# Aligned tensors, shorter chains, a written-out TensorE program and experts in pairs in a diffusion backbone

## The chip, the cores and the metric

The kernel runs on one core of one Trainium2 chip. The metric is the time of one execution of the program on the device, in microseconds (us); several executions are timed and their median is given. One further execution is taken with the hardware profiler; it has a time of its own, and the trace covers its span, from the first to the last instruction. The engines are called PE (TensorE, the matrix engine), DVE (VectorE), ACT (ScalarE), POOL (GpSimd) and SP (the queue that issues all transfers).

## The reference, cut to what matters

Two layers of a backbone in fp32 work on 256 latent tokens and, in layer 0, on 256 context tokens beside them (width 512 in layer 0, 256 in layer 1), with 1024 channels.

```python
for layer in range(DEPTH):                       # DEPTH = 2
    mod = s_lat @ w_ada[layer] + b_ada[layer]    # sh1, sc1, g1, sh2, sc2, g2
    u = modulate(rmsnorm(h, norm1_g[layer]), sh1, sc1)
    ...                                          # conv and mLSTM heads from one projection, then w_out
    h = h + g1 * (jnp.concatenate([y_conv, y_mlstm], axis=-1) @ w_out[layer])
    u2 = modulate(rmsnorm(h, norm2_g[layer]), sh2, sc2)
    h = h + g2 * channel_mixer(layer, u2, ...)   # layer 0: SwiGLU of 2816; layer 1: top 2 of 8 experts
    ...                                          # the same for the context tokens in layer 0
return rmsnorm(h, final_norm_g)

def swiglu(u, w1, w3, w2):
    return (jax.nn.silu(u @ w1) * (u @ w3)) @ w2
```

The experts are SwiGLUs of 1024 x 2816 each, and each token goes to two of the eight with softmax gates.

## The kernel before

**Weights.** All weights come as one stream of units of 128 x 2048 fp32 (1 MB), in halves of 512 KB. SP loads them into `raw` and, in the expert stage, into a ring of 11 halves (`raw`, `raw_more`). Each half is split for TensorE's fp32r format: ACT copies it to `whi` (line 660), DVE subtracts to get `wlo` (line 939). There are three such slots, so the split runs two units ahead of PE. Every product is three matmuls, hi x hi, hi x lo, lo x hi (`mm3`, lines 1486 to 1488). PE may use a half when `lo_ready` says so (`arrived`); it gives a unit back with `unit_used`.

**Order of work.** Each engine's program is written out by hand, with semaphores between them; a planner (`plan_fills`) numbers the fills of the eight PSUM banks by name, so that `t.full(name)`, `t.read(name)` and `t.free(name)` wait for a fill to be complete, for its reader, or for the reader of the bank's fill before.

**Opening.** PE multiplies the first four pairs of modulation units (`first_rows`, line 1579, raw fp32 weights) while the tokens arrive; ACT squares them (line 684), DVE adds the squares (line 1021), PE sums them over partitions (`norm_sum`, line 1515), ACT takes the root (line 690), DVE the reciprocal, PE spreads it (`spread_rstd`, line 1529). Between these, DVE copies row results (`first_rows` on DVE, line 1010) and PE turns them (`turn_first`, line 1589). In `norm`, for each of eight channel tiles, DVE scales (`scaled`, line 1059), ACT adds the shift and rounds (`u_hi`, line 699), DVE forms the rest (`u_lo`, line 1068).

**Feed-forward, layer 0.** Stationary: 128 x 128 pieces of weights; moving: 512 tokens of `u_hi`/`u_lo`, and for the second product of `hid_hi`/`hid_lo`.

**Router.** PE makes the tokens token-major (`utok`, eight fills, copied to `utok_hi` and `utok_lo`, line 1397), the logits and, from the choices, each token's slot in its expert (at most 128 slots a pass; a second pass would follow if one expert had more). `pick` is the one-hot matrix token x slot of each expert, `pickT` its transpose.

**Experts.** All engines loop over the eight experts. One expert has 33 units in a fixed order (`EXPERT_UNITS`): w1 and w3 in chunks of 512 hidden columns, and the w2 units of a chunk one chunk later. Here the 128 tokens of the expert (`xe_hi`, `xe_lo`, or `hT_hi`, `hT_lo`) are stationary, and 512 columns of weights are moving. `T` transposes the hidden chunk (line 2022). The next expert's tokens are gathered by matmuls with `pick` (line 1934, four fills of 4 x 128 columns, with u's hi and lo parts), after unit 29 (`NEXT_AT`). After unit 1 of the next turn (`BACK_AT`) the result y, scaled by the gates (`y_hi` on ACT, `y_lo` on DVE, line 1473), is given back to the tokens by matmuls with `pickT` (line 1954, 256 columns), and DVE adds it to h (line 1414). The last expert's y is given back after the loop, then comes the final norm and the store in two halves.

Of the kernel before, what the change touches and what calls it, by code (L numbers as in the profile page):

```python
# [13 lines left out]
P = 128  # L14
D = 1024
KT = D // P
# [9 lines left out]
NE = 8  # L26
# [56 lines left out]
BACK_AT = 1  # L83

# [125 lines left out]
def plan_fills():  # L210
# [76 lines left out]
    for i in range(4):  # L287
        f.add(f"gather {i}", 4 + i)
# [4 lines left out]
    for j, (m, c, h) in enumerate(EXPERT_UNITS):  # L293
        last = j + 1 == UPE or EXPERT_UNITS[j + 1][:2] != (m, c)
        if m != "w2" and last:
            f.add(f"{m} {c}", 2 * (c % 2) + (m == "w3"), u + j)
        if j == UPE - 1:
            f.add("y 0", 6, u + j)
            f.add("y 1", 7, u + j)
        if j == BACK_AT:  # L300
            for i in range(4):
                f.add(f"back {i}", 4 + i)
        if j in T_AT:
            f.add(f"T {T_AT[j]}", 4 + T_AT[j] % 2)
        if j == NEXT_AT:
            for i in range(4):
                f.add(f"next {i}", (5, 4, 0, 1)[i])
    per["expert"] = f.repeat(before, NE)
# [12 lines left out]
SPREAD_BANK = 7  # L321
FIRST_SPLITS = {2: 8, 3: 9, 5: 10}
# [3 lines left out]
def backbone(nc, stream, tokens, params, out):  # L326
# [5 lines left out]
    with ctx:  # L332
# [79 lines left out]
        with ExitStack() as stack:  # L412
            sb = tensors(stack)
            pick = sb("pick", [P, 2, NE + 1, P], f32r)
# [3 lines left out]
            xe_hi = sb("xe_hi", [P, KT, P], f32r)  # L418
            xe_lo = sb("xe_lo", [P, KT, P], f32r)
# [50 lines left out]
        class Counts:  # L470
# [31 lines left out]

            def full(self, name):
# [5 lines left out]
            def read(self, name, later_turns=0):  # L509

                b, n = FILLS.at[name][:2]
                return bank_read[b], self.at(bank_read[b], n + later_turns * FILLS_PER["expert"][b])
# [72 lines left out]
        UNIT_LOOP = {"expert": UPE, "pass": NE * UPE}  # L585
# [12 lines left out]
        def _(sp):  # L598
# [43 lines left out]
            sp.wait_ge(out_stored, 32)  # L642
# [3 lines left out]
        def _(act):  # L646
# [62 lines left out]
            for l in range(DEPTH):  # L709
# [136 lines left out]
                if l == 0:  # L846
                    for n, (g, c) in enumerate(FFN_STEPS):
# [6 lines left out]
                        if c < nf and c % 2:  # L854
# [14 lines left out]
            for i in range(0, 8, 2):  # L869
# [3 lines left out]
                copy(utok_hi[:, tt, 512 * half:512 * half + 512], ps[:, :]).then_inc(read_of(f"utok {i}"), 1)  # L873
# [4 lines left out]
            def gathered(name, i):  # L878
                act.wait_ge(*t.full(name))
                ps = bank_of(name)  # L880
                copy(xe_hi[:, 2 * i:2 * i + 4, :], ps[:, :].rearrange("p (k s) -> p k s", k=4)
                     ).then_inc(read_of(name), 1)

            with t.loop(passes, {**unit_loops("pass", fill_loops("pass")), y_hi_ready: NE}, 1) as i_pass:
                for i in (0, 2):
# [1308 lines left out]
```

## Time and profile before

| | us |
|---|---|
| median of 3 runs | 1765.87 (1765.12 to 1766.07) |
| the profiled execution | 1765.45 |
| its span | 1763.3 |
| PE busy in the span | 1696.7 (96%) |
| DVE busy | 1311.7 (74%) |
| ACT busy | 939.4 (53%) |
| mean granted clock of PE | 0.977 of full speed |

Busy time is the union of an engine's instructions. Matmuls are pipelined and their ends are modelled, so the spacing of their starts says more than their durations. A line number is a line of the kernel's file. "L1488" behind an arrow is who ended a wait.

### The profile page before, as it was taken

To read this page: it belongs to the slowest core of one execution; us is meant where nothing else is said; L and a number is where in the kernel's file an instruction comes from. 1 tells how busy PE (TensorE), PEld (TensorE's weight loads), DVE (VectorE), ACT (ScalarE), POOL (GpSimd) and SP (SyncE) were. 2 spreads that over 40 slices of the span, in tenths; PEclk is the share of its full clock that TensorE was granted. 3 is DMA by queue.
4 is the path that set the end of the run, shared out by engine and by line. 5 is a ranking of instruction groups with operands and counts; after the bars stand their busy time and mean duration, and the time that the engine had idled before them with its cause. 6 is when DMAs were issued, how large, how long until landed. Compare 5 with 4: busy or idle time off the path is not lost.

```text
span 1763.3 us, 25295 instructions
## 1 busy us (share of the span) xinstructions
PE 1696.7 (96%) x8420; PEld 1396.2 (79%) x8420; DVE 1311.7 (74%) x1816; ACT 939.4 (53%) x1224; POOL 41.0 (2%) x35
## 2 busy tenths in 40 slices
PE   7999999999999999899779999999999999999997
PEld 1776887788888888788678888888888888888886
DVE  3664657686666744666666989898898989899897
ACT  2443236432122222442445777787777777787775
POOL 0000000200000000100120000000000000000000
PEclk9999999999999999899987999999999999999998
DMA  7564211265555544152026989999898999999893
GB/s 286 192 208 166 81 40 49 72 210 183 180 191 191 173 157 146 60 187 90 26 71 216 382 330 364 346 329 377 304 391 301 385 325 362 351 327 378 296 396 121
DMA packets 111230, 407.42 MB, mean 231 GB/s; under 512 B 12352, under 2 KB 12352, under 8 KB 111040
## 3 DMA queue, kind: packets, MB, share of 16 engines
q1 hardware_dynamic: 111168, 406.59, 64.7%
q8 instruction: 40, 0.66, 0.1%
q14 instruction: 22, 0.18, 0.0%
HBM read 405.49 MB, written 1.05 MB: 231 GB/s over the span
## 4 chain that ended last, share of the span: by engine, by line
PE 85%; DVE 7%; issue 3%; ACT 3%; DMA 1%; DVEq 0%; POOL 0%; ACTq 0%; SPq 0%; POOLq 0%
PE bank L1486 25%; PE bank L1488 25%; PE bank L1487 24%; DVE wlo L939 2%; PE bank L1934 2%; PE bank L1579 1%; DVE h L1414 1%; PE bank L2022 1%; PE bank L1544 1%; PE bank L1566 1%; DMA raw<-stream 1%; ACT whi L660 1%; PE bank L1664 1%; PE bank L1798 1%; PE bank L1515 1%
## 5 line engine op out<-in xcount | busy, mean ns | idle before, releaser
L660 ACT ACTIVATE whi<-raw 128x1024 fp32r<-128x1024 f32 x456 | 460.4, 1053 | 361.4 <-PE bank L1488 350.1
L939 DVE TENSOR_TENSOR wlo<-raw,whi 128x1024 fp32r<-128x1024 f32 x456 | 537.6, 1220 | 66.9 <-ACT whi L660 62.0
L1486 PE MATMUL bank<-whi,xe_hi 128*128 128x512 f32 (+1 forms) x768 | 292.5, 381 | 3.6 <-DVE wlo L939 3.6
L939 DVE TENSOR_TENSOR wlo<-raw_more,whi 128x1024 fp32r<-128x1024 f32 x240 | 282.3, 1220 | 15.3 <-ACT whi L660 11.2
L1488 PE MATMUL bank<-whi,xe_lo 128*128 128x512 f32 (+1 forms) x768 | 287.6, 375 | 0.0
L1487 PE MATMUL bank<-wlo,xe_hi 128*128 128x512 f32 (+1 forms) x768 | 286.2, 373 | 0.0
L1486 PE MATMUL bank<-u_hi,whi 128*128 128x512 f32 (+1 forms) x672 | 249.7, 372 | 14.4 <-DVE u_lo L1068 5.8
L660 ACT ACTIVATE whi<-raw_more 128x1024 fp32r<-128x1024 f32 x240 | 242.6, 1054 | 22.8 <-PE bank L1488 21.0
L1487 PE MATMUL bank<-u_lo,whi 128*128 128x512 f32 (+1 forms) x672 | 247.4, 368 | 0.0
L1488 PE MATMUL bank<-u_hi,wlo 128*128 128x512 f32 (+1 forms) x672 | 247.2, 368 | 0.0
L1486 PEld LDWEIGHTS bank<-whi,xe_hi 128*128 128x128 f32 x768 | 144.9, 189 | 30.5 <-DVE wlo L939 6.6
L1488 PEld LDWEIGHTS bank<-whi,xe_lo 128*128 128x128 f32 x768 | 144.5, 188 | 27.7
L1487 PEld LDWEIGHTS bank<-wlo,xe_hi 128*128 128x128 f32 x768 | 144.8, 189 | 25.5
L1486 PEld LDWEIGHTS bank<-u_hi,whi 128*128 128x128 f32 x672 | 129.1, 192 | 37.3 <-issue 10.3
L1488 PEld LDWEIGHTS bank<-u_hi,wlo 128*128 128x128 f32 x672 | 129.1, 192 | 20.6
L1487 PEld LDWEIGHTS bank<-u_lo,whi 128*128 128x128 f32 x672 | 129.1, 192 | 19.8
L1486 PE MATMUL bank<-whi,hT_hi 128*128 128x512 f32 x352 | 139.3, 396 | 0.0
L1488 PE MATMUL bank<-whi,hT_lo 128*128 128x512 f32 x352 | 138.1, 392 | 0.0
L1487 PE MATMUL bank<-wlo,hT_hi 128*128 128x512 f32 x352 | 137.0, 389 | 0.0
L960 DVE SCALAR_TENSOR_TENSOR acc<-raw,condf,acc 128x512 f32<-128x512 f32 x140 | 101.5, 750 | 3.1
L1486 PE MATMUL bank<-whi,u_hi 128*128 128x512 f32 x224 | 91.7, 409 | 2.7 <-DVE v L1232 1.9
L1488 PE MATMUL bank<-whi,u_lo 128*128 128x512 f32 x224 | 88.2, 394 | 0.0
(242 smaller groups left out, 2044.2 us busy)
## 6 DMA issues: line engine op xcount, KB each, us to landing
raw<-stream SPq DMA_DIRECT2D x528, 512.0 KB, 5.9
raw_more<-stream SPq DMA_DIRECT2D x240, 512.0 KB, 5.9
h<-tokens SPq DMA_DIRECT2D x1, 2048.0 KB, 14.1
out<-result SPq DMA_DIRECT2D x2, 512.0 KB, 2.6
par<-params SPq DMA_DIRECT2D x1, 721.5 KB, 4.2
```

Of the source, the lines that this page charges most:

```text
L660: nc.scalar.activation(whi[slot_of_split(n)][:, c], src, ACT.Copy).then_inc(hi_ready, 1)
L939: TTn(wlo[slot_of_split(n)][:, c], raw_half(n, i)[0], whi[slot_of_split(n)][:, c].bitcast(f32), ALU.subtract).then_inc(lo_ready, 1)
L960: last = STT(dst, src, by, dst, ALU.mult, ALU.add)
L1414: last = STT(h[:, kt, 0:SEQ], ps[:, 256 * j:256 * j + 256], mod_col(1, 5, kt, 0), h[:, kt, 0:SEQ], ALU.mult, ALU.add)
L1486: mm(dst, a_hi, b_hi, start=start, stop=False)
L1487: mm(dst, a_hi, b_lo, start=False, stop=False)
L1488: return mm(dst, a_lo, b_hi, start=False, stop=stop)
L1515: ins = mm(bank_of(f"norm {tag}")[:, tt:tt + 1], src[:, tt * P:tt * P + P], ones[:, 0:1], start=first and tt == 0, stop=kt == KT - 1 and t ...
L1544: last = mm(ps[0:4, :], cond4[:, kt, :], w[sl][:, kk * 512:kk * 512 + 512], start=kt == 0 and w is whi, stop=kt == KT - 1 and w is wlo)
L1566: last = mm(ps[:, 2 * j + s:2 * j + s + 1], acc[:, tile, j * P:j * P + P], ones[:, 0:1], start=True, stop=True)
L1579: last = mm(bank_of(f"rows {cc}")[0:2, :], condf[:, kt, :], raw[n % SLOTS][:, kk * 512:kk * 512 + 512], start=kt == 0, stop=kt == KT - 1)
L1934: last = mm(ps[:, j * P:j * P + P], src[:, tt, kt * P:kt * P + P], pick[:, tt, ds(e, 1), :].rearrange("p a s -> p (a s)") if not isinstanc ...
```

## The change

It has five parts. (1) Two small tensors (`root_of_eps`, `gap`) are placed ahead of the tensors that begin with `square`. (2) Semaphores are raised per half where they were raised per whole: scaled, u_hi, y_hi, the result's store. (3) In the first norm DVE sums the squares before it copies the second rows, PE spreads the root half a unit earlier; root tables of ACT are loaded by small extra activations; two copies of `utok_lo` move to ACT and two ahead of the count. (4) PE's loop over experts is written out (`turns`). (5) Experts go in pairs: ACT and DVE loop over four pairs, `xe_hi` and `xe_lo` hold two experts, and the gather for both is one of 256 columns, eight fills spread behind units 29, 30 and 31 of the second.

```diff
+NEXT_FILLS = {NEXT_AT: range(4), NEXT_AT + 1: (4, 5), NEXT_AT + 2: (6, 7)}
...
+            for i in NEXT_FILLS.get(j, []) if x else []:
+                f.add(f"next {i}", (5, 4, 0, 1, 2, 3, 4, 1)[i])
+    per["pair"] = f.repeat(before, NE // 2)
...
+GAP = 416
...
+        root_of_eps = sb("root_of_eps", [P, 1])
         rstd = sb("rstd", [P, TT])
+        sb("gap", [P, GAP // 4])
...
-            xe_hi = sb("xe_hi", [P, KT, P], f32r)
-            xe_lo = sb("xe_lo", [P, KT, P], f32r)
+            xe_hi = sb("xe_hi", [P, 2, KT, P], f32r)
+            xe_lo = sb("xe_lo", [P, 2, KT, P], f32r)
...
+            def turns(self, trips, per):
+                before = dict(self.n)
+                for i in range(trips):
+                    self.n = dict(before)
+                    self.loops.append((i, per))
+                    yield i
+                    self.loops.pop()
...
-            for half in range(2):
-                sp.wait_ge(result_ready, half + 1)
-                c = slice(4 * half, 4 * half + 4)
+            for part in range(4):
+                sp.wait_ge(result_ready, part + 1)
+                c = slice(2 * part, 2 * part + 2)
                 sp.dma_start(out[:, c, :], result[:, c, :]).then_inc(out_stored, 16)
...
+            nc.scalar.activation(root_of_eps[:, :], cols("eps"), ACT.Sqrt)
...
+            def root_table():
+                nc.scalar.activation(root_of_eps[:, :], cols("eps"), ACT.Sqrt)
...
                 for kt in range(KT):
-                    act.wait_ge(*t.next(scaled_ready))
                     for s, c in sets(width):
-                        last = nc.scalar.activation(u_hi[:, kt, c], scaled[:, kt % 2, c], ACT.Identity,
-                                                    bias=mod_col(l, 3 * which, kt, s))
-                    last.then_inc(u_hi_ready, 1)
+                        act.wait_ge(*t.next(scaled_ready))
+                        nc.scalar.activation(u_hi[:, kt, c], scaled[:, kt % 2, c], ACT.Identity,
+                                             bias=mod_col(l, 3 * which, kt, s)).then_inc(u_hi_ready, 1)
...
+                    root_table()
                     for j in range(2):
                         act.wait_ge(*t.read(f"ffn 2 9 {j}"))
                         squares(6 + j, NT)
...
-            for i in range(0, 8, 2):
+            for i in (0, 2, 4, 5, 6, 7):
                 act.wait_ge(*t.full(f"utok {i}"))
...
+                with t.loop(NE // 2, {**unit_loops("pair", fill_loops("pair")), y_hi_ready: 4}, NE // 2):
+                    expert(0)
+                    expert(1)
             t.loops.append((passes - 1, fill_loops("pass")))
+            root_table()
...
             first_rows(0)
-            first_rows(1)
             for kt in range(KT):
                 dve.wait_ge(*t.next(square_ready))
...
+            first_rows(1)
             modulation(0, ADA_FIRST[0], f"turn {ADA_FIRST[0]}")
...
                 scale(0)
-                scale(1)
+                if width < NT:
+                    scale(1)
                 for kt in range(KT):
-                    dve.wait_ge(*t.next(u_hi_ready))
                     for s, c in sets(width):
+                        dve.wait_ge(*t.next(u_hi_ready))
                         last = STT(u_lo[:, kt, c], scaled[:, kt % 2, c], mod_col(l, 3 * which, kt, s),
...
+                    if kt == 0 and width == NT:
+                        scale(1)
...
+            low_tokens(1)
+            low_tokens(3)
             dve.wait_ge(*t.full("count"))
...
-            for i in range(1, 8, 2):
-                dve.wait_ge(*t.full(f"utok {i}"))
...
-                TTn(pick[:, :, 0, :], cols("iota").unsqueeze(1).broadcast_to([P, 2, P]),
-                    wide(slot_of[:, :, 0], P, [P, 2, P]), ALU.is_equal).then_inc(pick_ready, 1)
                 for tt in range(2):
-                    last = TTn(pick[:, tt, 1:NE, :], cols("iota").unsqueeze(1).broadcast_to([P, NE - 1, P]),
+                    last = TTn(pick[:, tt, 0:2, :], cols("iota").unsqueeze(1).broadcast_to([P, 2, P]),
...
-                            dve.wait_ge(*t.next(y_hi_ready))
                             for half in range(2):
+                                dve.wait_ge(*t.next(y_hi_ready))
...
-                        if (i, part, half) == (2, 1, 0):
+                        if (i, part, half) == (2, 0, 1):
                             spread_rstd(NT)
...
+            def gather(name, i, e):
+                src = (utok_hi, utok_lo)[i % 2]
+                pe.wait_ge(*t.free(name))
+                ps = bank_of(name)
+                for j in range(2):
+                    kt = 2 * (i // 2) + j
+                    for tt in range(2):
+                        last = mm(ps[:, 256 * j:256 * j + 256], src[:, tt, kt * P:kt * P + P],
+                                  pick[:, tt, e, :].rearrange("p a s -> p (a s)"), start=tt == 0, stop=tt == 1)
+                last.then_inc(full_of(name), 1)
...
                 for i in range(4):
+                    if i % 2 == 0:
+                        pe.wait_ge(*(t.free(f"{which} {2 + i // 2}") if which != "final back"
+                                     else t.read(f"y 1 {i // 2}", later_turns=NE // 2 - 1)))
                     pe.wait_ge(*t.free(f"{which} {i}"))
...
-                            if j == UPE - 1:
-                                for i in (2, 3, 1):
+                            if j == UPE - 1 and x:
+                                for i in (4, 5, 6, 7):
                                     pe.wait_ge(*t.read(f"next {i}"))
...
-                        if j == NEXT_AT:
-                            gather([f"next {i}" for i in range(4)], e + 1)
+                        for i in NEXT_FILLS.get(j, []) if x else []:
+                            gather(f"next {i}", i, ds(e + 1, 2))
+
+                for i_pair in t.turns(NE // 2, unit_loops("pair", fill_loops("pair"))):
+                    for x in range(2):
+                        expert(x, i_pair * 2 + x)
                 give_back("final back", NE)
```

## Rows read from the trace of the kernel before

**Rows 1.** The page: busy time by engine, a DMA queue, DMA issues.

```profile
PE 1696.7 (96%) x8420; PEld 1396.2 (79%) x8420; DVE 1311.7 (74%) x1816; ACT 939.4 (53%) x1224; POOL 41.0 (2%) x35
...
q8 instruction: 40, 0.66, 0.1%
...
raw<-stream SPq DMA_DIRECT2D x528, 512.0 KB, 5.9
...
out<-result SPq DMA_DIRECT2D x2, 512.0 KB, 2.6
```

**Rows 2.** Busy time by stretch: microseconds, busy (instructions) per engine, clock, DMA share, GB/s.

```profile
955.00:1034.77 79.77, 79.77 (x384) 66.53 (x384) 73.33 (x74) 60.39 (x66) 0.00 (x0) 1.00 0.97 360
1034.77:1134.49 99.72, 99.21 (x492) 83.15 (x492) 89.96 (x93) 76.51 (x84) 0.00 (x0) 1.00 0.94 347
```

**Rows 3.** The chain in order of time: start, microseconds, what.

```profile
953.30 1.91 PE bank L1954 x16
...
1134.49 3.52 PE bank L1934 x32
```

**Rows 4.** Timeline of PE: start, duration, operation; pairs that bound a run of matmuls.

```profile
359.99 0.39 PE L1486 MATMUL bank<-u_hi,whi 128*128 128x512 f32 x1
...
363.39 0.39 PE L1486 MATMUL bank<-u_hi,whi 128*128 128x512 f32 x1
...
439.72 0.39 PE L1486 MATMUL bank<-hid_hi,whi 128*128 128x512 f32 x1
...
443.92 0.39 PE L1486 MATMUL bank<-hid_hi,whi 128*128 128x512 f32 x1
...
1146.37 0.39 PE L1486 MATMUL bank<-whi,xe_hi 128*128 128x512 f32 x1
...
1151.18 0.39 PE L1486 MATMUL bank<-whi,xe_hi 128*128 128x512 f32 x1
...
1153.79 0.40 PE L1486 MATMUL bank<-whi,xe_hi 128*128 128x512 f32 x1
...
1161.49 0.40 PE L1486 MATMUL bank<-whi,xe_hi 128*128 128x512 f32 x1
```

**Rows 5.** Timeline of ACT and of PE at the turn of an expert.

```profile
1147.86 1.28 ACT L660 ACT_TABLE_LOAD   x1
...
1162.85 0.50 PE L1486 MATMUL bank<-whi,xe_hi 128*128 128x512 f32 x1 [0.51 <-DVE wlo L939]
```

**Rows 6.** Groups of one turn, 1034.77 to 1134.49: count, busy, mean ns, idle before.

```profile
L939 DVE TENSOR_TENSOR wlo<-raw,whi 128x1024 fp32r<-128x1024 f32 x36 | 42.4, 1220 | 3.2 <-ACT whi L660 2.9
...
L1404 DVE CAST xe_lo<-bank 128x512 fp32r<-128x512 f32 x2 | 1.4, 692 | 1.4 <-PE bank L1934 1.4
```

**Rows 7.** Timeline of ACT, DVE and PE in the opening.

```profile
18.41 2.19 ACT L684 ACTIVATE square<-h 128x512 f32<-128x512 f32 x4 [12.43 <-DMA h<-tokens]
...
24.66 4.33 DVE L1021 TENSOR_TENSOR squared<-squared,square 128x512 f32<-128x512 f32 x6
...
29.13 1.02 PE L1515 MATMUL bank<-par,squared 128*128 128x1 f32 x8 [3.04 <-DVE squared L1021]
...
31.34 4.96 PE L1579 MATMUL bank<-raw,condf 128*2 128x512 f32 x8
...
36.81 8.74 PE L1579 MATMUL bank<-raw,condf 128*2 128x512 f32 x20
```

**Rows 8.** The chain at the first norm of layer 1.

```profile
727.52 1.28 ACT L690
...
730.50 0.88 DVE scaled L1059 x2
```

**Rows 9.** The chain in the router.

```profile
930.92 1.25 DVE utok_lo L1397 x2
```

**Rows 10.** The chain at the end.

```profile
1746.98 0.75 DVE y_lo L1473
...
1747.85 3.57 PE bank L1954 x16
```

More of the change, by code:

```diff
@@ L286, in plan_fills @@
     before_pass = list(f.n)
-    for i in range(4):
-        f.add(f"gather {i}", 4 + i)
+    for i in range(8):
+        f.add(f"gather {i}", 4 + i % 4)
     f.add("gslot", 3)
@@ L292, in plan_fills @@
     before, u = list(f.n), ORDINAL[UNIT_AT["moe"]]
[L293 to L296, printed above, removed]
-        if j == UPE - 1:
[L298 to L304, printed above, removed]
-        if j == NEXT_AT:
-            for i in range(4):
-                f.add(f"next {i}", (5, 4, 0, 1)[i])
-    per["expert"] = f.repeat(before, NE)
+    for x in range(2):
+        for j, (m, c, h) in enumerate(EXPERT_UNITS):
+            last = j + 1 == UPE or EXPERT_UNITS[j + 1][:2] != (m, c)
+            if m != "w2" and last:
+                f.add(f"{m} {x} {c}", 2 * (c % 2) + (m == "w3"), u + UPE * x + j)
+            if j == UPE - 1:
+                f.add(f"y {x} 0", 6, u + UPE * x + j)
+                f.add(f"y {x} 1", 7, u + UPE * x + j)
+            if j == BACK_AT:
+                for i in range(4):
+                    f.add(f"back {x} {i}", 4 + i)
+            if j in T_AT:
+                f.add(f"T {x} {T_AT[j]}", 4 + T_AT[j] % 2)
+            for i in NEXT_FILLS.get(j, []) if x else []:
+                f.add(f"next {i}", (5, 4, 0, 1, 2, 3, 4, 1)[i])
+    per["pair"] = f.repeat(before, NE // 2)
     for i in range(4):
@@ L413, in backbone @@
             sb = tensors(stack)
[L414 removed]
+            pick = sb("pick", [P, 2, NE + 2, P], f32r)
             pickT = sb("pickT", [P, NE + 1, SEQ], f32r)
@@ L511, in read @@
                 b, n = FILLS.at[name][:2]
-                return bank_read[b], self.at(bank_read[b], n + later_turns * FILLS_PER["expert"][b])
+                return bank_read[b], self.at(bank_read[b], n + later_turns * FILLS_PER["pair"][b])
             def free(self, name):
@@ L583, in backbone @@
         outputs = [scan_steps(), [s for s in scan_steps() if s[0] < 2]]
-        UNIT_LOOP = {"expert": UPE, "pass": NE * UPE}
+        UNIT_LOOP = {"pair": 2 * UPE, "pass": NE * UPE}
         def unit_loops(kind, extra=None):
@@ L880, in gathered @@
                 ps = bank_of(name)
-                copy(xe_hi[:, 2 * i:2 * i + 4, :], ps[:, :].rearrange("p (k s) -> p k s", k=4)
+                copy(xe_hi[:, :, i:i + 2, :], ps[:, :].rearrange("p (k x s) -> p x k s", k=2, x=2)
                      ).then_inc(read_of(name), 1)
-            with t.loop(passes, {**unit_loops("pass", fill_loops("pass")), y_hi_ready: NE}, 1) as i_pass:
-                for i in (0, 2):
+            with t.loop(passes, {**unit_loops("pass", fill_loops("pass")), y_hi_ready: 2 * NE}, 1) as i_pass:
+                for i in range(0, 8, 2):
                     gathered(f"gather {i}", i)
@@ L1437, in _, with expert @@
                                         ).then_inc(read_of("gslot"), 1)
-                with t.loop(NE, {**unit_loops("expert", fill_loops("expert")), **per_expert}, NE) as e:
+                def expert(x, e):
                     for j, (m, c, part) in enumerate(EXPERT_UNITS):
-                        split(ahead[0] + j)
+                        split(ahead[0] + UPE * x + j)
                         if j == 0:
                             dve.wait_ge(*t.read("gslot"))
-                            dve.wait_ge(*t.free("back 3"))
+                            dve.wait_ge(*t.free(f"back {x} 3"))
                             chain(nc.vector.tensor_copy(gcol[:, :], gslot[:, ds(e, 1)]))
@@ L1923, in _ @@
             pe.wait_ge(gates_split, 1)
-            def gather(names, e):
-                for i in range(4):
-                    src = (utok_hi, utok_lo)[i % 2]
-                    pe.wait_ge(*t.free(names[i]))
-                    ps = bank_of(names[i])
-                    for j in range(4):
-                        kt = 4 * (i // 2) + j
-                        for tt in range(2):
-                            last = mm(ps[:, j * P:j * P + P], src[:, tt, kt * P:kt * P + P],
-                                      pick[:, tt, ds(e, 1), :].rearrange("p a s -> p (a s)") if not isinstance(e, int)
-                                      else pick[:, tt, e, :], start=tt == 0, stop=tt == 1)
-                    last.then_inc(full_of(names[i]), 1)
+            def gather(name, i, e):
[4 more added lines that the diff above has]
+                    kt = 2 * (i // 2) + j
+                    for tt in range(2):
+                        last = mm(ps[:, 256 * j:256 * j + 256], src[:, tt, kt * P:kt * P + P],
+                                  pick[:, tt, e, :].rearrange("p a s -> p (a s)"), start=tt == 0, stop=tt == 1)
+                last.then_inc(full_of(name), 1)
             def give_back(which, e):
-                for half in range(2):
-                    pe.wait_ge(*(t.free(f"back {2 + half}") if which == "back"
-                                 else t.read(f"y {half}", later_turns=NE - 1)))
-                if which == "back":
+                if which != "final back":
                     for i in range(4):
@@ L1961, in _ @@
                 pe.wait_ge(*t.next(pick_ready))
-                gather([f"gather {i}" for i in range(4)], 0)
+                for i in range(8):
+                    gather(f"gather {i}", i, slice(0, 2))
                 pe.wait_ge(*t.next(pick_ready))
@@ L1972, in _ @@
                     pe.wait_ge(*t.free(f"PT {i}"))
-                    pe.wait_ge(*t.read(f"gather {i}"))
+                    pe.wait_ge(*t.read(f"gather {4 + i}"))
                     ps = bank_of(f"PT {i}")
```

129 lines of the change are left out of this document (70 added, 59 removed).

## The prediction

> **What bounds the kernel now.** I read the page first: TensorE (PE) is busy 96% of the span and is most of the chain that ended last [rows 1]. Then the busy time by stretch: from 955 us to the end the eight experts run, and one turn of the expert loop takes 99.72 us, in which PE is busy 99.21, VectorE (DVE) 89.96, ScalarE (ACT) 76.51 and the DMA engines 0.94 of the time, at a full granted clock [rows 2]. So in nearly half the kernel a PE instruction less is time less, but DVE and the DMA engines stand close behind. Within a turn, the chain gives the price of each PE block [rows 3], and the timeline the spacing of matmuls (start to start) and PE's only visible stall [rows 4, 5]. Outside the experts I read the opening, one norm (three of width 512 follow its pattern), the router and the end, where PE waits for others [rows 7 to 10].
>
> The sum is made against the profiled execution, 1765.45 us (span 1763.3 and 2.15 around it), which lies 0.4 under the median of the runs.
>
> **Gathers in pairs.** Before, each turn has 32 matmuls of 128 columns, 3.52 us [rows 3]. After, each pair has 32 of 256 columns. A matmul of 256 columns costs 1.91/16 = 0.12 us in the give-back [rows 3], so 32 cost 3.8. Saved: 2 x 3.52 - 3.8 = 3.2 us a pair, 12.8 in four. A 128-column matmul at 0.11 is evidently held by its weight load, so the width is nearly free; the bounds are 3.0 and 3.3 a pair.
>
> **Alignment.** In the program as built, the tensors whi, wlo, u_hi and u_lo start at multiples of 128 bytes in a partition; everything from square on (hid_hi, pick, xe_hi, hT_hi, y_hi) starts 64 past one. root_of_eps (32 bytes as placed) and gap (416) move these by 448, to a multiple of 512. The spacing of 512-column matmuls [rows 4]: with u_hi streamed and whi as weights, both aligned, 3.40 us over 15 = 0.2267; with hid_hi streamed, in the same stage, 4.20 over 18 = 0.2333; with whi streamed and xe_hi as weights 4.81 over 21 = 0.2290; the same just after the give-back 7.70 over 33 = 0.2333. I take it that the aligned spacing comes everywhere. The feed-forward layer has 22 x 8 x 3 = 528 such matmuls on hid: 528 x 6.6 ns = 3.5 us. An expert has 372 matmuls of 512 columns, 36 of them after the give-back (until the next transposes): 336 x 2.3 ns + 36 x 6.6 ns = 1.0 us, 2.0 a pair. The lower bound of all this is nothing: the spacing could follow from what runs beside it. By the Trainium skill ("TensorE: Matmul & The Clock Gate", Back-to-back issue gap) the gap depends on the column count N alone, N/2.4 plus a fixed 2.5 ns, about 216 ns here. By it alignment would give nothing (the first rival below); the rows, at 227 to 233 for one N, do not agree with it.
>
> **The turn's boundary.** Before, each new turn begins with an ACT table load of 1.28 us ahead of the next weight split; DVE then runs late through the give-back, and PE stalls at 1162.85: the third matmul after the one at 1161.49 was due at 1162.18, so 0.67 us [rows 4, 5]. Inside a pair ACT and DVE do not turn, the load goes, and y_lo starts half by half; the stall goes there (four times). But at that boundary the 3.5 us of gather are gone too, in which DVE caught up; laid out from the rows (unit of 12 matmuls 2.72, two splits 2.36 to 2.44 [rows 6]) DVE arrives there with no slack, so I leave 0.3 of stall each. At the three boundaries between pairs the stall stays and grows by 0.24, since PE comes 36 x 6.6 ns sooner. Together 4 x (0.3 - 0.67) + 3 x 0.24 = -0.8.
>
> **A new wait.** PE now gathers fills 6 and 7 between the second-last and the last unit and then waits, before the last unit, until they are read. DVE's copy of fill 7 takes 0.69 [rows 6] and can begin only when the fill is full; queued ahead on DVE are two splits (2.4 us), which by my layout end just then. Behind the wait stand the last unit, and ACT and DVE with y. Bounds 0.7 and 0.7 + 2.4; I take 1.0 a pair, 4.0 in all.
>
> **PE's program written out.** PE's loop costs nothing visible at the turn (0.23 spacing straight through [rows 4]), so nothing is gained. Its code grows by seven copies. So far PE's fetch is 40 packets of 16 KB, 0.66 MB [rows 1], which is about the code written once. Each copy adds about four packets, so some 27 more, 0.44 MB beside 277 MB of weights. The first turn, 955 to 1034.77, runs code that no earlier turn had run, with the DMA engines at 0.97, and PE is busy 79.77 of 79.77 us [rows 2]. So I cost it at nothing; the prefetch hides it.
>
> Experts in all: -12.8 - 8.0 (alignment) - 0.8 + 4.0 = **-17.6 us**.
>
> **Opening.** The square sums on DVE stand behind first_rows(1), which waits for PE until 23.3; the tokens' squares begin at 18.41, the adds end at 29.0, and PE waits 3.04 us for them; after that wait its next matmuls run at half speed (8 in 4.96 us, where the 20 that follow take 0.437 each, so 3.5 for 8) [rows 7]. With the copy moved behind the adds, these run from about 19.6, 0.7 each, and end at 24.7, before PE asks at 26.1. So -3.04 - 1.5 = -4.5 us; late next is PE's own chain of row products, whose loads move with it. The table load moved to the start leaves this path as well, and the earlier spread helps only DVE. Bounds -3.0 and -6.0.
>
> **Norms.** Before, scaled, u_hi and u_lo of the first tile follow in whole tiles: 0.88 + 0.91 + 0.9 [rows 8]. In halves the first u_lo is out about 0.7 sooner, which counts where PE is the slower afterwards (the norm at 338 us: -0.7). At 730 DVE paces all eight tiles, so nothing, rather +0.15 for its waits; but the table load of 1.28 goes there [rows 8]: -1.1. If ACT's new load fell into a busy place it would cost up to its 1.28; it is issued while ACT waits.
>
> **Router.** The two copies just ahead of pick (1.25 us [rows 9]) leave the chain; pick for two experts takes two operations for one (+0.4), DVE's read of the pass count now stands there bare, and the first gather is wider at half clock: -0.2, bounds -1.5 and +0.8.
>
> **End.** The give-back starts after half of y (one ACT copy and one DVE copy sooner, the latter 0.75 [rows 10], the former about as long: -1.4); the table load of 1.28, as at 727 us [rows 8], lies partly over PE's last sums: -0.65, about half; its 16 matmuls take 3.57 us, 1.87 times the 1.91 within a turn, since PE idled before them [rows 3, 10], and with a shorter idle some of that may return: -0.6; the last store is half as large (2.6 us for 512 KB [rows 1]): -0.3. Together -3.0, bounds -1.5 and -4.5.
>
> **Sum.** -17.6 - 3.5 (feed-forward alignment) - 4.5 - 0.7 - 1.1 - 0.2 - 3.0 = -30.6: 1734.9 from 1765.45, with the 0.4 to the median about 1735 us. Its own range is 1730 to 1741.
>
> **Rivals.** *Alignment does nothing.* Then 3.5 + 8.0 - 0.7 us are missing: 1746. For it: the 0.2333 after the give-back begins with no change of operands [rows 4]. Against: hid_hi and u_hi differ in little else. Chance 0.17.
> *DVE becomes the bound.* Its work per expert is unchanged, 89.96 busy, with many small gaps; at the forecast turn of some 97.5 us it is at 92%. It decides if DVE cannot pass below about 98.6 us a turn; then 9 us are lost: 1744. Against: much of its idle time is waiting for ACT, which waits for PE. Chance 0.12.
> *The doubled loops of ACT and DVE are fetched anew.* Three turns of one fetch each, priced like a loaded transfer, 5.9 us [rows 1]: 1735 + 18 = 1753. So far no turn but the first shows it. Chance 0.07. By the Trainium skill ("Runtime: NRT & Kernel Launch", Instruction fetch mechanics) a taken branch to a target outside a small window of code forces a fetch; for PE, now straight, that speaks for the change, for the longer loops against it.
> *PE starves for instructions.* Slower than before. Place: PE in the experts, when each of the 27 new packets is late. It decides from 30.6/27 = 1.1 us a packet; at 5.9 us each it is +159 - 31, 1894. Against: the first turn [rows 2]. Chance 0.03.
>
> **Chances.** Forecast 0.57; the four rivals 0.39; 0.04 for a larger gain (1722 to 1730, if the clock holds at the end and no stall stays). The range 1728 to 1747 holds the forecast, the first two rivals and a little more. A difference under 0.2% (3.5 us) can't be told from none. Faster 0.95, same 0.02, slower 0.03.
>
> **What would show it.** Right: in the experts, two turns in about 195 us where they took 199.4; gather blocks of 3.8 us once a pair, split 16, 8 and 8; 512-column spacing 0.227 everywhere; a PE wait of about 1 us before the last unit of each second expert; four table loads fewer of each kind; the norm sums of the opening at 26 us and not 29. Wrong: spacing still 0.229 or 0.233; DVE without idle time and PE waiting for wlo more than twice a pair; gaps in PE that no semaphore ends.

## The result, and the profile after

The changed kernel takes 1754.87 us (median; 1754.03 to 1755.57) where the kernel before takes 1765.67: ratio 0.9935, interval 0.9924 to 0.9947, so 10.8 us are gained. The prediction was 1735 with a range of 1728 to 1747: the direction was right, the time lies outside. The profiled execution has a span of 1752.2 us for 1763.3, 11.1 less, and the stages below add up to that difference.

The page first: busy time by engine and the two queues on which code is fetched (queue: packets, MB, share).

```profile
PE 1682.7 (96%) x8292; PEld 1374.9 (78%) x8292; DVE 1310.4 (75%) x1817; ACT 931.6 (53%) x1223; POOL 41.3 (2%) x35
...
q8 instruction: 69, 1.13, 0.3%
q14 instruction: 55, 0.45, 0.1%
```

PE has 128 instructions fewer than in [rows 1] and is busy 14.0 us less. Its code queue carries 29 packets more, where 27 were forecast. The queue that was not forecast is q14, of ScalarE and VectorE: 55 packets, where the page of before has 22:

```profile
q14 instruction: 22, 0.18, 0.0%
```

Busy time by stretch, two periods of a pair of experts, from gather to gather (columns as in [rows 2]), and what PE waited for in the first (total us, times, longest):

```profile
1116.37:1318.44 202.07, 197.85 (x951) 163.56 (x950) 179.66 (x184) 150.35 (x166) 0.00 (x0) 1.00 0.94 344
1318.44:1521.56 203.12, 198.10 (x950) 163.36 (x950) 179.67 (x183) 150.37 (x166) 0.00 (x0) 1.00 0.93 341
```

```profile
PE bank L1524 <- DVE wlo L968: 3.4, 3, 1.3
PE bank L1524 <- DVE xe_lo L1436: 0.9, 1, 0.9
```

A pair was to take some 195 us and took 199.4 before. It takes 202 to 203: the experts became slower. Two things are seen. PE is busy 197.85 us, only 0.57 less than in two turns before (2 x 99.21), although the gathers alone should take 3.2 away; so the other matmuls became slower. And PE idles 4.2 us, where it idled 1.0.

The idle time stands at the branch of the loops. The chain in order of time (start, us, what) from the last products of a pair, and the DMA queues between 1130 and 1150 us:

```profile
1130.51 0.68 ACT y_hi L688
1131.19 3.12 issue
1134.83 1.08 issue
1135.91 1.07 ACT whi L677
```

```profile
q14 instruction: 6, 0.05, 0.7%
```

After its last product ScalarE has nothing to wait for and does nothing until its table load at 1134.62; the first weight split of the new turn begins at 1135.91. Before, the last two products, 1.27 us from 1146.58, were followed by the table load at 1147.86 [rows 5]:

```profile
1146.58 1.27 ACT L671 ACTIVATE y_hi<-bank,gcol 128x512 fp32r<-128x512 f32 x2 [0.74 <-PE bank L1488]
```

Of the six packets of code in the window, four begin in the gap, between 1132.7 and 1135.9 us. Inside a pair (the boundary at 1028 us) neither a table load nor such a gap is left, as forecast.

The spacing of matmuls, by pairs of starts on PE's timeline: 33 matmuls on hid in the feed-forward layer, then 36 in an expert.

```profile
439.96 0.40 PE L1524 MATMUL bank<-hid_hi,whi 128*128 128x512 f32 x1
...
447.66 0.39 PE L1524 MATMUL bank<-hid_hi,whi 128*128 128x512 f32 x1
...
1177.11 0.39 PE L1524 MATMUL bank<-whi,hT_hi 128*128 128x512 f32 x1
...
1185.47 0.39 PE L1524 MATMUL bank<-whi,xe_hi 128*128 128x512 f32 x1
```

7.70/33 = 0.2333 on hid, as before, and 8.36/36 = 0.2322 in the expert, where most of a turn had 0.2290 [rows 4]. The alignment brought nothing in the one and a loss in the other.

The router went the other way. The chain, first before, then after (gathers, slots of the gates, transposes of pick):

```profile
932.83 7.09 PE bank L1934 x32
939.92 3.31 PE bank L1968 x16
943.23 3.54 PE bank L1978 x16
```

```profile
922.59 5.65 PE bank L1971 x32
928.24 1.68 PE bank L2004 x16
929.92 1.83 PE bank L2014 x16
```

From the first gather to the first give-back it is 20.47 us before (953.30 in [rows 3]) and 14.75 after. The granted clock shows the difference (columns as above; before, then after):

```profile
936.00:942.00 6.00, 6.00 (x30) 6.00 (x30) 1.46 (x3) 0.60 (x1) 0.00 (x0) 0.50 0.83 337
```

```profile
926.00:932.00 6.00, 6.00 (x52) 5.96 (x52) 2.33 (x5) 2.87 (x7) 0.00 (x0) 0.99 0.98 397
```

Both come out of a pause at 1.2 GHz. With matmuls of 256 columns PE is back at 2.4 GHz some 4 us into the gathers; with 128 columns it runs through all of them, the slots and the transposes at 1.2. It is so in every trace of the whole model, the runs below included: the clock is back 3.4 to 4.4 us after the first gather in the seven with 256 columns, and 13 to 21 in the six with 128.

The opening and the end, from the chain: PE's norm sums and the first matmul of layer 0, and the last products, give-back and sums (the last line is the sums of before, of which the last four lay beside a table load).

```profile
26.43 0.98 PE bank L1553 x8
...
44.24 0.43 PE bank L1524
```

```profile
1736.93 0.70 ACT y_hi L688
...
1738.59 2.17 PE bank L1989 x16
1740.84 3.98 PE bank L1553 x32
```

```profile
1751.42 3.03 PE bank L1515 x28
```

The sums stand at 26.43 for 29.13 [rows 7] and the first matmul at 44.24 for 49.28. At the end the give-back takes 2.17 us for 3.57 and starts 1.69 after the last matmul for 3.0 [rows 10].

So the 11.1 us are: opening to the end of the feed-forward layer -6.9 (DVE's last add there at 716.90 for 723.76), the norm behind it -2.2, the router -6.9, the experts +8.0, the end -3.1.

### The profile page after: what moved, and what is told of

Read it like the earlier page. It is cut to its first block, busy times and chain, and to the rows that moved or that the text cites. A ratio compares the mean times of both kernels' runs of the same rounds, so it can differ in the third digit from the quotient of the medians.

```text
span 1752.2 us, 25019 instructions
## 1 busy us (share of the span) xinstructions
PE 1682.7 (96%) x8292; PEld 1374.9 (78%) x8292; DVE 1310.4 (75%) x1817; ACT 931.6 (53%) x1223; POOL 41.3 (2%) x35
## 3 DMA queue, kind: packets, MB, share of 16 engines
q8 instruction: 69, 1.13, 0.3%
## 4 chain that ended last, share of the span: by engine, by line
PE 89%; DVE 5%; issue 3%; ACT 2%; DMA 1%; POOL 0%; DVEq 0%; ACTq 0%; SPq 0%; POOLq 0%
PE bank L1524 26%; PE bank L1526 26%; PE bank L1525 26%; DVE wlo L968 1%; PE bank L1617 1%; PE bank L1971 1%; PE bank L2059 1%; PE bank L1582 1%; PE bank L1604 1%; DMA raw<-stream 1%; PE bank L1989 1%; PE bank L1702 1%; PE bank L1553 1%; PE bank L1836 1%; DVE h L1446 0%
## 5 line engine op out<-in xcount | busy, mean ns | idle before, releaser
L1525 PEld LDWEIGHTS bank<-wlo,xe_hi 128*128 128x128 f32 x768 | 144.8, 189 | 26.7
```

The source lines that it names most:

```text
L1525: mm(dst, a_hi, b_lo, start=False, stop=False)
```

## The experiments

The two theories for the experts: (a) the spacing follows from the start addresses, but not as I had it; (b) the doubled loops of ScalarE and VectorE are fetched anew at each branch. The rivals: spacing comes from the work beside it; VectorE is simply too late.

**The spacing by itself.** TensorE alone, 80-odd pairs of start addresses:

```diff
+            for n in range(30): mm(bank[1][:, :], wt["a"][:, :], mv["a"][:, :], start=n == 0, stop=n == 29)
+            for n in range(30): mm(bank[1][:, :], wt["a"][:, :], mv["b"][:, :], start=n == 0, stop=n == 29)
...
```

From letter to letter the tensors start 64 bytes further past a multiple of 512, a at such a multiple.

> Leaves out the whole model: TensorE alone streams 512 columns of zeros, 30 matmuls for each of some 80 pairs of start addresses (moving tensor, weights), every other engine idle; only the spacing of the matmuls counts. Theory 'start addresses': the spacing follows from how the two start addresses stand to each other, as in the changed kernel, where u and the weight halves start at the same remainder by 512 (128) and run at 0.2267 us, while xe and hid (remainder 0, before 64) meet whi (128) and run at 0.2333: groups with equal remainders 0.227, the others up to 0.233. My prediction's own form, 'each tensor aligned for itself': 0.227 where both start at a multiple of 512. Rival 'what runs beside it': with all other engines idle, one spacing for all groups, within 1 ns.

Measured, in the chain, 30 matmuls a line. The weights are wt_a in L369 to L373 and wt_b in L377 and L378; the moving tensors are a to e, then a and b; L434 is mv_a with weights that start as far from a multiple of 512 as it does.

```profile
135.72 6.80 PE bank L369 x30
142.51 6.88 PE bank L370 x30
149.40 6.98 PE bank L371 x30
156.38 6.99 PE bank L372 x30
163.37 6.84 PE bank L373 x30
...
191.07 7.00 PE bank L377 x30
198.07 6.82 PE bank L378 x30
...
585.54 6.80 PE bank L434 x30
```

No other engine runs, and still there are four values. What counts is how far the moving tensor starts behind the weights, by 256 bytes: 0 gives 0.2267 to 0.228, 64 gives 0.2293, 128 gives 0.2327, 192 gives 0.2333. It is not each tensor's own alignment: L378 has both 64 past a multiple of 512 and is nearly as fast as L369. The other pairs of the eight moving tensors and eight weights give the same four values. This explains the rows so far but one, the 0.2333 just after the give-back [rows 4]. u and whi both start 128 past a multiple of 512: 0.2267. Before, whi (128) streamed over xe (64): 64, 0.2290; hid (64) over whi (128): 192 by 256, 0.2333. After, xe and hid start at 0: 128 either way, 0.232 to 0.233. By the Trainium skill ("TensorE: Matmul & The Clock Gate", Back-to-back issue gap) the gap of an isolated matmul follows from the column count alone, N/2.4 plus 2.5 ns. Back to back this case shows 0.2267 to 0.2333 us for one column count, and the measurement decides.

**The gap set right.** All these tensors 128 past a multiple of 512, like whi and u:

```diff
-GAP = 416
+GAP = 32
```

> The changed kernel with a gap of 32 bytes in place of 416, so that xe, hid, hT and y start at remainder 128 by 512 as whi, wlo and u do. Theory 'start addresses': 744 expert matmuls a pair fall from 0.2334 to 0.2267, 5.0 us a pair, 20 in four, and 528 in the feed-forward layer save 3.5: 1755 - 23 = 1732. Rivals 'aligned for itself' and 'what runs beside it': spacing stays 0.233 or gets no better, 1755 within 2.

1740.25 us, 14.6 less than the changed kernel (against before 0.9853, 0.9836 to 0.9870). A pair, and 39 matmuls of an expert:

```profile
1113.48:1313.09 199.61, 194.34 (x950) 163.13 (x949) 179.47 (x183) 150.42 (x166) 0.00 (x0) 1.00 0.93 349
```

```profile
1169.80 0.39 PE L1524 MATMUL bank<-whi,xe_hi 128*128 128x512 f32 x1
...
1178.64 0.39 PE L1524 MATMUL bank<-whi,xe_hi 128*128 128x512 f32 x1
```

8.84/39 = 0.2267. PE's busy time falls by 3.5 a pair, 14 in four, and the three blocks on hid with what lies between them, from first start to last, go from 290.4 us to 287.7. Of this sum of 17 about 14.6 arrive: the stall at the loops' branch is still there and takes some back (in the pair shown PE idles 5.3 us, in place of 4.2), and in this execution the first block on hid starts 1.8 us later.

**The gap in the kernel before.**

```diff
         rstd = sb("rstd", [P, TT])
+        sb("gap", [P, 16])
```

> The kernel before with nothing but a gap of 64 bytes ahead of the same tensors, which brings xe and hid from remainder 64 to 128. Theory 'start addresses': the feed-forward layer saves 528 x 6.6 ns = 3.5 us, the experts 336 x 2.3 ns + 36 x 6.6 ns = 1.0 us a turn, 8 in all: 1765.7 - 11.5 = 1754. Rivals: 1766 within 2, spacing 0.229 and 0.233 as before.

1761.56 us (0.9970, 0.9958 to 0.9983): 5.0 gained, half of what was expected. The spacing became 0.227 everywhere and the blocks on hid gained 2.9 us (290.5 to 287.7). But a turn fell only from 99.71 to 99.34: PE's busy time by 0.65, not 1.0, and its wait for wlo at the turn grew by 0.3. (The trace is of an execution of 1767.31 us, which lost 4.6 us ahead of the first block on hid, so it is used for turns and blocks only.)

**The loops written out.** ScalarE and VectorE as four pairs in a row:

```diff
-                with t.loop(NE // 2, {**unit_loops("pair", fill_loops("pair")), y_hi_ready: 4}, NE // 2):
+                for _ in t.turns(NE // 2, {**unit_loops("pair", fill_loops("pair")), y_hi_ready: 4}):
...
-                with t.loop(NE // 2, {**unit_loops("pair", fill_loops("pair")), **per_pair}, NE // 2) as i_pair:
+                for i_pair in t.turns(NE // 2, {**unit_loops("pair", fill_loops("pair")), **per_pair}):
```

> The changed kernel with the pair loops of ScalarE and VectorE written out too, so that neither branches back. Theory 'the doubled loops are fetched anew': after the branch ScalarE's next instruction comes 4.3 us and VectorE's 3.8 us late, PE then idles 4.2 us a pair; all of it goes at three turns, and the table load after the turn with it: 1755 - 3 x 4 = 1743, code packets fewer around 1133, 1336 and 1538 us. Rival 'VectorE is the bound' (it arrives at the give-back late whatever its code does): the stalls of PE on wlo stay, a gain under 4 us, 1751 to 1755. Rival 'a longer program starves the engines': slower than 1757.

1744.41 us, 10.5 less than the changed kernel (0.9877, 0.9860 to 0.9893). A pair, and PE's waits in it:

```profile
1118.25:1316.17 197.92, 197.06 (x950) 163.67 (x949) 179.88 (x183) 147.97 (x164) 0.00 (x0) 1.00 0.96 350
```

```profile
PE bank L1524 <- DVE xe_lo L1436: 0.9, 1, 0.9
```

Three periods add up to 593.8 us for 607.0; the first gather stands 2.1 us later in this execution, so less arrives in the whole. No wait for wlo is left; VectorE is as busy as before, so it was not the cause. The table load behind the branch goes with the loop (ScalarE has two instructions less a pair), so this run does not part the load from the fetch.

**One loop written out.** VectorE's alone, ScalarE's left a loop:

```diff
-                with t.loop(NE // 2, {**unit_loops("pair", fill_loops("pair")), **per_pair}, NE // 2) as i_pair:
+                for i_pair in t.turns(NE // 2, {**unit_loops("pair", fill_loops("pair")), **per_pair}):
```

> The changed kernel with VectorE's loop alone written out, ScalarE's still a loop over pairs. Theory: both engines' fetches run side by side, and ScalarE's was the later (next instruction at 1134.3, first split at 1135.9, after 4.3 us), so nearly nothing comes back: 1752 to 1755, PE's stall at the turn still 3 to 4 us. Rival 'VectorE's chain of give-back adds sets the stall': half of the gain of writing out both or more, under 1750.

1755.99 us (0.9939, 0.9917 to 0.9961), nothing gained; PE waits 3.7 us a pair for wlo. ScalarE's late branch is enough. VectorE's loop with ScalarE written out was not tried.

**The doubled loops alone**, in the kernel before:

```diff
-                with t.loop(NE, {**unit_loops("expert", fill_loops("expert")), **per_expert}, NE) as e:
+                with t.loop(NE // 2, {s: 2 * n for s, n in per_turn.items()}, NE // 2) as i_pair:
+                    for x in t.turns(2, per_turn):
+                        e = i_pair * 2 + x
...
```

> The kernel before with nothing but the expert loops of ScalarE and VectorE holding two experts in place of one (four turns); TensorE's loop, gathers and tensors as before. Theory 'the doubled loops are fetched anew': 4 us late at three turns, less the stall of 0.5 that goes inside each of four pairs: 1766 + 12 - 2 = 1776, with code packets at each of the three turns. Rival 'the late turn comes from the pairs' other parts' (y in halves, more fills): 1763 to 1766.

1778.08 us (1.0073, 1.0056 to 1.0090), 12.6 slower. A turn without a branch of the two engines, and one with it:

```profile
1034.97:1133.97 99.00, 99.00 (x493) 83.25 (x491) 89.86 (x92) 73.91 (x82) 0.00 (x0) 1.00 0.95 350
1133.97:1239.41 105.44, 102.09 (x492) 85.20 (x491) 89.95 (x92) 76.56 (x84) 0.00 (x0) 0.97 0.89 326
```

The first is 0.7 better than a turn before [rows 2], the second 5.7 worse (the other two with a branch 4.3 and 4.4), and PE's clock falls in it. The turns of before have the table load too, so these microseconds are not the load. The late branch comes with the length of the loops and needs nothing else of the change.

**How long is too long.** Waits that are always fulfilled, in the loops of the kernel before:

```diff
                     for j, (m, c, part) in enumerate(EXPERT_UNITS):
+                        for n in range(8):
+                            act.wait_ge(*((params_loaded, 16), (tokens_loaded, 16))[n % 2])
...
                     for j, (m, c, part) in enumerate(EXPERT_UNITS):
+                        for n in range(8):
+                            dve.wait_ge(*((params_loaded, 16), (tokens_loaded, 16))[n % 2])
```

> The kernel before with idle instructions in two loops, waits that are always fulfilled: ScalarE's body grows from 167 to 233 instructions, VectorE's from 197 to 263; nothing else changes. Bodies of 167 and 197 came round without a fetch, those of 331 and 399 did not. Theory 'a limit of 256 instructions': VectorE's next instruction comes some 3.8 us after its branch and ScalarE's at once; TensorE waits 2 to 4 us at seven turns: 1766 + 7 x 3 = 1780 to 1794. If the limit lies higher, neither: 1766 to 1769 (the added waits are short and both engines have idle time). If it lies below 233, both: 1786 to 1796.

1802.62 us (1.0209, 1.0188 to 1.0230), above all three forecasts. The bodies are longer than the expectation has them: with eight waits a unit the page lists 27423 instructions where before it lists 25295, 133 more a turn on each of the two engines. From branch to branch the traces have 299 instructions on ScalarE and 329 on VectorE for 166 and 196 before, and not 233 and 263. A turn takes 104 to 106 us, and each shows fetches (here 1152 to 1168 us):

```profile
q14 instruction: 6, 0.05, 0.8%
```

So 166 and 196 instructions come round at once, 299 and 329 do not. Both bodies lie above the limit that the expectation supposed, so its three cases stay untested; where between these lengths the limit lies, whether it is one for both engines, and whether it hangs on where the body begins, is open.

**Gathers of 128 columns.**

```diff
...
-                        last = mm(ps[:, 256 * j:256 * j + 256], src[:, tt, kt * P:kt * P + P],
-                                  pick[:, tt, e, :].rearrange("p a s -> p (a s)"), start=tt == 0, stop=tt == 1)
+                    for x in range(2):
...
+                            last = mm(ps[:, 256 * j + P * x:256 * j + P * x + P], src[:, tt, kt * P:kt * P + P],
+                                      pick[:, tt, one, :].rearrange("p a s -> p (a s)"), start=tt == 0, stop=tt == 1)
...
```

> The changed kernel with each gather matmul of 256 columns replaced by two of 128, in the router and in the pairs; all else the same. My term for the pairs: 3.2 us a pair more, 12.8 in four, 1755 + 12.8 = 1768. If the wide gather is also what brought TensorE's clock back early in the router, the gather there takes 7.1 us again and what follows stays slow: 7 more, 1775. Rival 'the gather lies beside VectorE's work': part of the 3.2 is hidden behind the copies of the fills, 1755 to 1762; and the clock in the router rises as in the changed kernel.

1782.05 us, 27 slower than the changed kernel. The three periods of a pair are longer by 3.3 us on the mean (205.1 to 206.5 us), so the gathers' term holds: 13.4 in four. The router, in the chain:

```profile
927.46 13.91 PE bank L1973 x64
941.37 3.31 PE bank L2006 x16
944.68 3.54 PE bank L2016 x16
```

Slots and transposes are as slow as before, 26.7 us lie between first gather and give-back for 14.75, and the clock is 0.50 until past 944 us. The edit changes the gathers alone, so the wide gather is what brought the clock back. (The gather also starts 4.9 us later in this execution, for which the edit has no reason.)

**Both mends.** The gap of 32 bytes with the two edits of the loops above:

```diff
-GAP = 416
+GAP = 32
...
-                with t.loop(NE // 2, {**unit_loops("pair", fill_loops("pair")), y_hi_ready: 4}, NE // 2):
+                for _ in t.turns(NE // 2, {**unit_loops("pair", fill_loops("pair")), y_hi_ready: 4}):
...
```

> The changed kernel with both mends, the gap of 32 bytes and the loops of ScalarE and VectorE written out. Theory 'two independent losses': the pair of 197.9 us without loops falls by the 3.5 us of PE's busy time that the gap alone took off a pair (197.85 to 194.34), the feed-forward layer by 3: 1744.4 - 14 - 3 = 1727. Rival 'VectorE or the weight stream is next': VectorE is busy 179.9 us a pair and the stream moves 69 MB a pair at up to 360 GB/s, 192 us; if either paces, part of the 3.5 comes back as waits for wlo or for data: 1731 to 1738.

1725.97 us (0.9773, 0.9757 to 0.9790). A pair takes 194.30 us, PE is busy 193.44 of it, and its only wait is the 0.9 for xe_lo. Together the mends give 28.9 us, more than the 14.6 and 10.5 that each gives alone: without the branch the gap's gain arrives whole. VectorE (179.68 busy) and the weight stream (0.97, 359 GB/s) allow this pace.

**PE's loop back**, in that kernel:

```diff
-                for i_pair in t.turns(NE // 2, unit_loops("pair", fill_loops("pair"))):
+                with t.loop(NE // 2, unit_loops("pair", fill_loops("pair")), NE // 2) as i_pair:
```

> The kernel of e4 with TensorE's expert program as a loop over pairs again, in place of four pairs written out; ScalarE and VectorE stay written out. Theory 'a body that is too long is fetched anew' applied to TensorE: before, its loop of one expert (595 instructions as listed, matmul and weight load counted as one) came round with no code packet; with two experts (1159) it is either still short enough, then 1726 within 2 and no more than some 45 packets on its queue, or it is fetched at three turns and PE stands 2 to 6 us at each: 1732 to 1744 and about as many packets as written out (69). My prediction's step (PE's program written out is worth nothing) stands in the first case only.

1755.85 us, 30 slower, outside both expectations. The chain at a turn, and PE's code packets between 1121 and 1146 us:

```profile
1130.55 0.49 PE bank L1524
1131.04 3.94 issue
1134.98 0.58 PE bank L1525
1135.56 0.43 PE bank L1526
```

```profile
q8 instruction: 4, 0.07, 1.5%
```

PE stands 4.5 us before the matmul at 1130.55 and 3.9 more behind it, and then runs at 1.2 GHz for a while (0.43 a matmul): 8 to 13 us a turn. The profile puts the first wait down to a wlo of VectorE, but VectorE is no later than in the kernel with both mends: there its two splits ahead of the turn start at 1123.02 and PE goes on at 1125.60, here they start at 1123.28. Of the code packets three begin between 1126 and 1135 us. So PE most likely stood for its own code both times.

**The new wait moved** behind the last unit of a pair, in the kernel with both mends:

```diff
-                            if j == UPE - 1 and x:
...
                         last.then_inc(unit_used, 1)
+                        if j == UPE - 1 and x:
+                            for i in (4, 5, 6, 7):
+                                pe.wait_ge(*t.read(f"next {i}"))
```

> The kernel of e4 (gap of 32 bytes, all three loops written out) with TensorE's wait for the fills of the next pair moved from before the last unit of a pair to behind it. Theory 'the new wait costs what the chain shows': 0.9 us a pair, four times, go, since the copy of fill 7 (0.69 us) ends within the last unit's 2.8 us: 1726 - 3.6 = 1722.4. Rival 'it only moves': VectorE stands behind the same copy, its next wlo comes as late as before and PE waits for that: 1725 to 1727.

1719.91 us (0.9746, 0.9727 to 0.9765), the best version, 46 us under the kernel before. A pair:

```profile
1109.27:1302.44 193.17, 193.17 (x951) 163.17 (x950) 179.65 (x183) 147.89 (x164) 0.00 (x0) 1.00 0.97 360
```

PE no longer idles at all. The wait had cost 1.13 a pair.

**The opening alone**, the second copy of row products moved behind the adds in the kernel before:

```diff
             first_rows(0)
-            first_rows(1)
...
+            first_rows(1)
             modulation(0, ADA_FIRST[0], f"turn {ADA_FIRST[0]}")
```

> The kernel before with one edit: VectorE's copy of the second row product stands behind the adds of the square sums. My step 'opening' gives 4.5 us for this copy alone (bounds 3.0 and 6.0): 1766 - 4.5 = 1761.3, and the first matmul of layer 0 at some 44.8 us in place of 49.28. In the changed kernel it stands at 44.24. Rival 'the table load and the earlier spread, which moved with it, carry the gain': under 2 us, 1764 or more.

1758.88 us (0.9960, 0.9946 to 0.9974): 6.7 gained (4.6 to 9.5). The norm sums run at 26.08 and the first matmul of layer 0 at 43.81 for 49.21; and it and the next run at 2.4 GHz, where before the first twelve ran at 1.2 (0.43 apart). The copy alone carries the gain. (The traced execution, 1754.12, is the shortest of five, so its trace shows more than the median gained.)

## Why the prediction was wrong, step by step

Forecast -30.6, measured -11.1 in the profiled executions. In the order of the sum:

**Gathers in pairs**, -12.8: right. Narrow gathers cost 3.3 us a pair more.

**Alignment**, -8.0 and -3.5: wrong, the first failing step, in its cause and in its sign. I read the rows rightly (0.2267 for u with whi, 0.2290 and 0.2333 for the others) and had the addresses, but took "both aligned" for the cause. u and whi are not aligned to 512; they merely start at the same remainder. The gap of 416 set the others to remainder 0, away from whi. The feed-forward layer got nothing for -3.5, and the experts lost 2.6 us a pair (PE's busy time fell 0.57, not 3.2). Its sign hung on a number I had in hand: the difference of the two starts. Set right in the kernel before, the addresses are worth 2.9 in the feed-forward layer and 1.3 of PE's time a pair (0.8 of the pair's time), where I had 3.5 and 2.0, so the term was too large as well.

**The turn's boundary**, -0.8: right inside a pair (no table load, no stall), wrong between pairs, the second failing step. I had a stall of 0.9 there and it is 3.4: the doubled loops are fetched anew. That was my third rival, at 0.07, with 5.9 us a turn; three periods show 13.2 in all, 4.4 each, against the loops written out. That its 1753 us lies near the measured 1754.87 is luck: it kept the whole gain of the alignment. The trace of before could not refute it, since there the bodies were short enough; "so far no turn but the first shows it" was evidence about another length of body. By the Trainium skill ("Runtime: NRT & Kernel Launch", Instruction fetch mechanics) a branch out of a small window of code forces a fetch; all five runs on loops agree, and that deserved more than 0.07.

**The new wait**, +4.0: right, 0.9 us of waiting and 1.13 of time a pair.

**PE's program written out**, nothing: right for the loop of before as far as its rows go, which came round without a fetch (that edit alone was not run), but the step missed what it does for the pairs: a loop over pairs costs PE some 30 us.

The experts thus came to +8.0 in place of -17.6. Set right in the changed kernel, the spacing gives 14.0 of the 25.6 between (four times 3.5) and the loops 13.2, a little more than the whole.

**Opening**, -4.5: -5.0 at the first matmul, within its bounds; the copy alone gives 4.6 to 9.5 us, with a trace that shows 2.4 GHz from the first matmul of layer 0 on. **Norms**, -0.7 and -1.1: the first can't be told apart from the opening (-6.9 together for -5.2), the second is -2.2, mis-sized: the first tile in halves, which I had at nothing there, takes 0.49 + 0.52 + 0.88 for the 0.88 + 0.91 + 0.9 of [rows 8]. **End**, -3.0: -3.1, though by other parts: the earlier start gave 1.3 for 1.4, the give-back 1.4 for 0.6, and the table load only 0.3 for 0.65. The load of 1.28 had covered the last sums: they take 3.9 us on PE's timeline in both kernels, but 3.03 of them stood in the chain before, 3.98 after. The agreement in the sum is in part luck.

**Router**, -0.2: wrong, -6.9, outside its bounds. The two copies leave the chain as forecast (1.1 us less from the first matmul of the router to the gather), but I had booked the wider gather at half clock as a cost and left out what it does to the clock: 5.7 us from the first gather to the give-back. This gain, which no step foresaw, hid that much of the miss; with both mends the kernel takes 1725.97, under the whole range.

The rivals: *alignment does nothing* was too mild. *VectorE becomes the bound* from 98.6 us a turn is refuted: at 96.6 PE runs without a gap. *PE starves* does not happen to straight code.

## What to carry to other kernels

Where 512-column matmuls set the pace, compare the start addresses of what streams and of the weights by 256 bytes, and place them at the same remainder; aligning each for itself can make it worse. Before a loop body is doubled, count its instructions and look for code packets at the branch; here bodies of ScalarE and VectorE up to 196 instructions came round, and from 299 on none did (TensorE takes more), so such turns are better written out. A term whose rows are read rightly can still have the wrong sign, so test the rule behind it on every row that it must explain.

## What the runs showed of the hardware

- TensorE's spacing for 512 columns of these types is 0.2267, 0.2293, 0.2327 or 0.2333 us as the moving tensor starts 0, 64, 128 or 192 bytes behind the weights by 256, with all other engines idle. Something else enters in small part: a difference of 0 gave 0.2267 in some groups and 0.228 in others, and before, 0.2333 stood for a while after each give-back where 0.2290 was due [rows 4]. What sets this was not tried.
- Loop bodies of ScalarE and VectorE of 166 and 196 instructions came round at once; 299 and 329, 327 and 389, and 331 and 399, were fetched at every branch, at 4 to 6 us a turn. TensorE's body of 595 (a matmul and its weight load as one) came round, 1159 did not, at 8 to 13 us.
- After a pause TensorE stayed at 1.2 GHz through 64 gathers of 128 columns and what followed, some 20 us, and was back at 2.4 GHz some 4 us into the same gathers at 256 columns.
